# Gate matmuls in the slots of a prompt attention: an even count in place of a count that follows the score tiles

## The edit

The number of gate matmuls in a slot came from a function of the score tiles that stand in the same slot. The function is now given the same tile count for all jobs, and then returns 6 for each of the 192 slots (1152 / 192), with a chunk ending in every fourth.

```diff
-    tiles_of = [len(job[4]) for job in jobs] + [0] * LEAD
-    pieces = even_pieces([tiles_of[j] + tiles_of[j + 2] + tiles_of[j + 4] for j in range(NJ)], 3 * NF, CHUNK)
+    pieces = even_pieces([1] * NJ, 3 * NF, CHUNK)
     ended = list(itertools.accumulate(pieces))
     ends = [j for j in range(NJ) if pieces[j] and ended[j] % CHUNK == 0]
     last = [ends[3 * i + 2] + LEAD for i in range(NF)]
     split_at = {(last[i - 2] if i >= 2 else 0) + 2: i for i in range(1, NF)}
```

## The computation

```python
pr = _split_proj(jnp.einsum('btd,de->bte', h, lw['w_in']) + lw['b_in'])   # with 3 * 1024 columns 'merge_gate'
o_a, nsa_state = nsa_fn(pr, lw, rel_bias)       # compressed, selected and window branch:
#   s = jnp.einsum(q, k) * scale + bias; p = _masked_softmax(s, mask); o = jnp.einsum(p, v)
o = g[:, :, 0] * o_c + g[:, :, 1] * o_s + g[:, :, 2] * o_w
...
g = jax.nn.sigmoid(gate_pre.reshape(B, T, N_BRANCH, D_MODEL))
x = x + jnp.einsum('btd,de->bte', jnp.sum(g * u, axis=2), w_out)
```

## Baseline

| | |
|---|---|
| time, median of 3 runs | 2315.08 us (2314.88 to 2315.59) |
| the profiled execution: its own time, its span | 2314.45 us, 2312.8 us |
| busy over the span: TensorE, VectorE, ScalarE, GpSimd | 92%, 37%, 30%, 14% |
| prompt attention, first to last update of its accumulator | 464.4 to 920.7 us |
| granted TensorE clock, mean | 0.955 of full speed |

### Its profile

How to read it: one execution, slowest core, us unless ns; L and a number is a source line. 1 busy time by engine, 2 the same in 40 slices (tenths; PEclk the granted TensorE clock), 3 DMA queues, 4 the chain that set the end, 5 groups by cost and what they waited for, 6 DMA issues and landing times. The chain is left out here.

```text
span 2312.8 us, 36392 instructions
## 1 busy us (share of the span) xinstructions
PE 2123.1 (92%) x14280; PEld 1430.9 (62%) x14280; DVE 848.6 (37%) x1636; ACT 687.8 (30%) x1271; POOL 332.8 (14%) x245
## 2 busy tenths in 40 slices
PE   3888968799999999899999799895999999999998
PEld 2436645477776767555666566563666666666666
DVE  4211142365555555546152545234222222222233
ACT  5212222245454545254332233212111111111121
POOL 3200032320000000001002211003501401401400
PEclk7898989899999999999999899996999999999999
DMA  6421352310111110312112054302111111111101
GB/s 211 129 73 37 113 179 79 98 38 27 49 31 45 31 36 21 87 28 76 46 36 70 21 171 150 112 0 64 46 54 45 54 45 45 54 45 47 52 27 75
DMA packets 189717, 153.30 MB, mean 66 GB/s; under 512 B 9168, under 2 KB 176230, under 8 KB 189290
## 3 DMA queue, kind: packets, MB, share of 16 engines
q1 hardware_dynamic: 180170, 138.96, 19.8%
q0 software_dynamic: 4640, 10.60, 1.6%
q10 hardware_dynamic: 4800, 2.30, 0.3%
HBM read 124.66 MB, written 31.33 MB: 67 GB/s over the span
## 5 line engine op out<-in xcount | busy, mean ns | idle before, releaser
L418 PE MATMUL ps<-hH,wH 128*128 128x352 f16 x1632 | 337.7, 316 | 48.6 <-ACTq L391 28.6
L418 PE MATMUL ps<-hL,wH 128*128 128x352 f16 x1632 | 337.6, 316 | 0.0
L418 PE MATMUL ps<-hH,wL 128*128 128x352 f16 x1632 | 336.6, 316 | 0.0
L418 PEld LDWEIGHTS ps<-hH,wH 128*128 128x128 f16 x1632 | 160.9, 99 | 139.0 <-issue 49.5
L405 DVE SCALAR_TENSOR_TENSOR wL<-w,wH 128x1024 f16<-128x1024 f32 x102 | 124.9, 1225 | 328.2 <-ACT wH L398 313.3
L418 PEld LDWEIGHTS ps<-hL,wH 128*128 128x128 f16 x1632 | 161.5, 99 | 87.0
L418 PEld LDWEIGHTS ps<-hH,wL 128*128 128x128 f16 x1632 | 161.3, 99 | 86.7
L418 PE MATMUL ps<-mH,wH 128*128 128x352 f16 x960 | 196.5, 314 | 6.9 <-DVEq L391 6.9
L418 PE MATMUL ps<-mH,wL 128*128 128x352 f16 x960 | 196.4, 314 | 0.0
L418 PE MATMUL ps<-mL,wH 128*128 128x352 f16 x960 | 196.4, 314 | 0.0
L398 ACT ACTIVATE wH<-w 128x1024 f16<-128x1024 f32 x102 | 106.8, 1047 | 248.3 <-PE ps L418 225.4
(11 more groups left out here) (413 smaller groups left out, 2868.0 us busy)
## 6 DMA issues: line engine op xcount, KB each, us to landing
w<-in_mlp_w SPq DMA_DIRECT2D x64, 512.0 KB, 3.8
w<-in_w_in SPq DMA_DIRECT2D x36, 512.0 KB, 3.9
hH<-gates SPq DMA_DIRECT2D x24, 528.0 KB, 3.6
gates<-cmpT SPq DMA_DIRECT2D x20, 528.0 KB, 3.1
paw<-in_w_in SPq DMA_DIRECT2D x16, 512.0 KB, 5.1
hL<-in_w_branch SPq DMA_DIRECT2D x24, 256.0 KB, 3.6
xTd<-xT SPq DMA_DIRECT2D x1, 4224.0 KB, 12.4
xT<-xTd SPq DMA_DIRECT2D x1, 4224.0 KB, 12.3
```

Of the source, the lines that this page charges most:

```text
L418: ins = nc.tensor.matmul(k.ps[:, 3 * parity + c, 0:CH], w[:, kt, :], x[:, kt, c * CH:(c + 1) * CH], start=(kt == 0 and x is inH and w is w ...
```

## Expected

TensorE was taken as the bound in the prompt attention, about 461 us. Moved gate matmuls cancel; minus 2 us for chunk ends and plus 2.5 us for weight splits give about plus 0.5 us: 2315.5 us, range 2309 to 2325.

## Measured

New time over old: 0.9957, so close to no change.

| | before | after |
|---|---|---|
| median of 20 runs | 2314.26 us (2311.28 to 2326.63) | 2304.14 us (2300.31 to 2316.51) |
| ratio to before | | 0.9957, 95% interval 0.9946 to 0.9968 |
| TensorE in the prompt attention, from its first values product to its last | 457.3 us | 449.1 us |
| passes 1, 2, 3, 4 of it | 111.7, 114.7, 115.5, 115.4 us | 114.5, 111.7, 111.7, 111.2 us |
| the same from the first gate matmul on; pass 1 of it | 461.0, 115.3 us | 451.3, 116.7 us |

A forecast was written before the change was run, and what follows sets the result against it.

The forecast's parts named there:

- gate matmuls moved from small to large slots would cost and save the same: Prompt attention: about 35 us of TensorE work moves, added in full in large slots and taken off in full in small.
- the slots of query tiles 0 to 3 hold about 10.6, 9.2, 7.7 and 6.2 gate matmuls: Prompt attention, before the change: gate matmuls per slot by the sizing rule; with six everywhere about 58 a pass move.
- The failed step: Small slots: fewer chunks end there, saving up to a third of TensorE's 6.4 us wait for ScalarE's emptying: minus 2.
- Plus 2.5: Small slots: about six weight splits on VectorE, 1.22 us each, meet 0.4 us of slack, costing 0.4 us each.
- The slower side: 72 small slots: the chain between engines sets the pace, 0.15 us stall each, plus 11 us; chance of slower 0.32.

## Looking back

### Why the prediction was wrong

The prediction was 2315.5 us, within a range from 2309 to 2325; the kernel took 2304.14.

The main cause of the gain: TensorE waited at the starts of gate chunks (24 matmuls that add up in one bank) until ScalarE had emptied the one bank that all of them use, and with six gate matmuls in every slot it hardly does. In passes 2 to 4 the step from a slot's last score matmul to its first gate matmul fell from 21.6 to 12.9 us, 8.7 of the 11.1 us gained there; the first pass lost 1.4 us. The wait has two roots, and each was put on the chip by itself. With pieces that are smooth (from 12 down to 2 or 3 a slot, without jumps) but weighted as before, and most of the small slots' chunks beginning in slots of the selected branch, the kernel took 2300.96 us and the step 13.6 us. With such smooth pieces but the chunks beginning one slot later, in the window branch, it took 2307.44 us and the step 19.0. With the first starts but ragged pieces, 1 matmul before a chunk's start, it took 2310.20 us and the step 18.8. The kernel before had both: starts in window slots, and ends after pieces of 1 to 3. In its passes 2 to 4 the gaps before a chunk's start, from the last gate matmul of a slot to the first of the next, exceeded those of the smooth kernel in the same slots by 12.6 us, 1.4 us of it a values product in pass 4 that waited for VectorE. Starts in window slots made up 8.6 us of that, of which the smooth kernel with the later starts had 4.5 us in the same slots, so place alone explains about that much. Of the 12.6 us, 4.1 us stands at four starts whose emptying came behind a weight split on ScalarE. In the ragged kernel with the first starts, a piece of 1 cost 0.75 and 0.54 us where such a split stood ahead of the emptying and 0 to 0.4 us where none did, so short pieces and splits act together; no run left the splits out, and how the rest is shared between them stays open.

Point by point:

- That gate matmuls moved from small to large slots would cost and save the same: right. In passes 2 to 4 the last four query tiles became longer and the first four shorter; the steps between gate matmuls summed to 107.6 and 107.3 us. The kernel with the weighting kept and the pieces smooth ended close to the even one in those passes (333.2 against 334.6 us).
- That the slots of query tiles 0 to 3 hold about 10.6, 9.2, 7.7 and 6.2 gate matmuls, and those of tile 7 about 2.5: the function gives means of 10.2, 8.8, 7.2 and 5.8, and 4.9 in tile 7, whose slots share their sizing with the small ones of the next pass. So 49 matmuls a pass moved and not 58, which the balance of the point above leaves without effect. The means are near for the first four tiles, and this is where the reading went astray: the function cuts pieces at chunk ends, so they were 1, 20, 4, 17, 7, 12 in one query tile. The prediction took the mean for the slot.
- The failed step: "Fewer chunks end in small slots, about 4.5 a pass for 6.9, which saves up to a third of the 6.4 us: minus 2." The recorded waits went from 6.4 us to none, and the step from score to gate matmul, which has the unrecorded part too, fell by 8.7 us in three passes. The term was sized by the count of chunk ends in the small slots, and that was the wrong count: the smooth weighted kernel still has six a pass in the first three query tiles, for 6.9 before, and its recorded waits in passes 2 to 4 are 1.0 us. What counts is the TensorE work between the last matmul of a chunk and the first of the next. It must cover an emptying of 0.55 us and the time around it, 0.35 us from the start of the last matmul to that of the emptying where ScalarE was free. The gap over a chunk's end, from the start of its last matmul to the start of the next chunk's first, was never under 0.96 us in passes 2 to 4 with the full emptying, and without a chunk's end it was 0.48, 0.70 and 0.93 us in window slots of the first three query tiles and, in selected ones, 0.88 and 0.99, 1.10 and 1.20, 1.31 and 1.42 us. Leaving out 344 of the 352 columns of the emptying, with the pieces of before, took 6.1 us off the kernel.
- "Plus 2.5" for weight splits that land in short slots: the mechanism was right and the size near. Recorded waits of values products for VectorE over the stage went from 1.2 to 5.7 us. The step from gate matmul to values product, which has the unrecorded part too, rose by 2.0 us in the first pass, where one combine came behind a split that took VectorE 2.82 us (1.70 us in the kernel before, 1.22 us in later ones). In passes 2 to 4 it stayed (29.6 and 29.5 us): the splits cost 3.5 us in the changed kernel, and the kernel before lost 3.3 us in this step in other slots, 1.4 us of it behind one split in pass 4.
- The slower side, a chain of scores, maximum, exponential and turn that sets the pace of short slots, 2326 us: with six in every slot it did not show outside of slots with a split. With 1 and 11 by turns the kernel took 2322.09 us and the values products waited for VectorE's combine and ScalarE's copy; whether that is this chain or VectorE's load in slots with one gate matmul was not separated.

The Trainium skill's page "Perfetto Trace Analysis", section "Matmuls", advises letting independent matmul groups rotate through PSUM banks, so that one group's evacuation overlaps the next group's matmuls. These traces agree with the reason given: with one bank for all gate chunks and the full emptying, no chunk started less than 0.96 us after the last matmul of the one before. A second bank for the gates was not tried on the chip. The Trainium skill's page "PSUM — Partial Sum Buffer", section "PSUM bank collisions raise a hardware error", says that two engines may not access one bank and quadrant at the same time, whatever the columns; no run here shows that. By it, the free columns beside the values product, which VectorE reads, would not serve as that second bank.

### What to carry to other kernels

Where filler matmuls share one accumulation bank, place the group boundaries where the other work between the last matmul of one group and the first of the next is longer than the emptying and the time around it (here 0.96 us), and avoid a very short piece before a boundary, above all where the emptying engine has another long instruction in between. Before sizing such a change, print the list of pieces: a rule with a cut at group ends can be ragged where its mean is smooth. Waits as a view records them are a lower bound: 5.7 us were recorded in passes 2 to 4 against the 8.7 us that came back, so compare the gaps between starts too. And count a stage from a point that stands ahead of all work that the change moves: counted from the first values product, pass 1 seems to lose 2.8 us, and counted from the first gate matmul 1.4 us.

### What was not expected of the hardware

One of VectorE's weight splits at the start of the stage took 2.82 us in the changed kernel and 2.83 us in the smooth weighted one, and two took 1.88 and 1.70 us in the kernel before, against 1.22 us for the later ones. GpSimd was busy there (2.94 of 3.0 us in the changed kernel, 470 to 473 us) and idle in the small slots of the second pass; that it is the cause was not tested. Two executions of the changed kernel repeated the four passes of the stage within 0.01 us each, while they came to the stage 9.0 us apart (462.6 and 471.6 us). A difference of a microsecond inside a stage can be read from one profile here, where the whole time needs many runs. What makes the stretch ahead of the stage vary stays open.
